# Four PSUM banks for the combining products, and a new order of the spreading products and the gather

### What is the reference?

```python
gate = (one_hot(g_idx, N_GROUPS)[:, :, None] * (p_g_top[:, 0, None, None] * w_inner[:, None, :]))
out = jnp.zeros_like(h)                                       # h: 256 tokens x 1024
for g in range(N_GROUPS):                                     # 4 groups of 8 experts
    a = jnp.einsum('td,edf->tef', h, w_gate[g])               # 1024 -> 512
    u = jnp.einsum('td,edf->tef', h, w_up[g])
    hid = jax.nn.silu(a) * u * gate[:, g, :, None]
    out = out + jnp.einsum('tef,efd->td', hid, w_down[g])     # 512 -> 1024
```

### What was edited?

The four groups of combining products get a bank each, 6, 7, 0 and 1, and no longer wait for the addition of an earlier group; the gather, which also uses banks 0 and 1, waits for all four additions in return. The spreading products move from behind the up product to behind the gate product and the combining (in a layer's first pair: behind the gate product). The gather of the next pair, which stood behind the transposes of the activations, is cut in two: the first half (bank 0) stands ahead of the transposes, the second (bank 1) behind. On DVE the making of the next pick and the copy of `spread` move ahead of `hidden`.

```diff
+COMB_BANK = [6, 7, 0, 1]
...
                         xh = xr[:, t, 512 * h:512 * (h + 1)]
-                        dve.tensor_tensor(xh, xh, ps[:, 6 + h, :], ALU.add).then_inc(comb_added, 1)
+                        dve.tensor_tensor(xh, xh, ps[:, COMB_BANK[g], :], ALU.add).then_inc(comb_added, 1)
...
                         add_pair(r - 1)
-                    hidden(r)
                     dve.wait_ge(spread_psum, r + 1)
                     if not last:
                         make_pick(p + 1)
                     spread_out(r)
+                    hidden(r)
                     if not last:
                         gathered(r + 1)
...
-                def gather(r):
-                    pe.wait_ge(pick_ready, r + 1)
-                    for k in range(2):
-                        for j in range(KD // 2):
-                            c = 4 * k + j
-                            last = group(ps[:, k, P * j:P * (j + 1)],
-                                         [(hn[:, t, P * c:P * (c + 1)], pick[:, t, :].bitcast(F32)) for t in range(TT)])
-                        last.then_inc(gather_psum, 1)
+                def gather(r, k):
+                    if k == 0:
+                        pe.wait_ge(pick_ready, r + 1)
+                    for j in range(KD // 2):
+                        c = 4 * k + j
+                        last = group(ps[:, k, P * j:P * (j + 1)],
+                                     [(hn[:, t, P * c:P * (c + 1)], pick[:, t, :].bitcast(F32)) for t in range(TT)])
+                    last.then_inc(gather_psum, 1)
...
                         done_c.then_inc(gu_psum, 1)
-                        if i == 0 and not first:
-                            combine(r - 1, p)
-
-                    if first:
-                        pe.wait_ge(gate_ready, l + 1)
-                    for t in range(TT):
-                        group(ps[:, 4, P * t:P * (t + 1)], [(pick[:, t, :], ident_r[:, :])])
-                    group(ps[:, 4, T:T + 4],
-                          [(pick[:, t, :], gate_parts[:, t, bass.ds(2 * p, 2), :].rearrange("p e k -> p (e k)"))
-                           for t in range(TT)]).then_inc(spread_psum, 1)
+                        if i == 0:
+                            if first:
+                                pe.wait_ge(gate_ready, l + 1)
+                            else:
+                                combine(r - 1, p)
+                            for t in range(TT):
+                                group(ps[:, 4, P * t:P * (t + 1)], [(pick[:, t, :], ident_r[:, :])])
+                            group(ps[:, 4, T:T + 4],
+                                  [(pick[:, t, :], gate_parts[:, t, bass.ds(2 * p, 2), :].rearrange("p e k -> p (e k)"))
+                                   for t in range(TT)]).then_inc(spread_psum, 1)
+
+                    if not last:
+                        if not first:
+                            pe.wait_ge(comb_added, 4 * r)
+                        gather(r + 1, 0)
                     pe.wait_ge(hid_ready, r + 1)
                     for f in range(KF):
                         last_t = nc.tensor.transpose(ps[:, 2, P * f:P * (f + 1)], hid[:, P * f:P * (f + 1)], ident[:, :])
                     last_t.then_inc(hidT_psum, 1)
                     if not last:
-                        gather(r + 1)
+                        gather(r + 1, 1)
...
                     pe.wait_ge(down_sb, 2 * r + 2)
                     for g in range(4):
                         t, h = g // 2, g % 2
-                        if g >= 2:
-                            pe.wait_ge(comb_added, 4 * r + (g - 1))
-                        group(ps[:, 6 + h, :], [(spread[:, P * t:P * (t + 1)], part[h])
+                        group(ps[:, COMB_BANK[g], :], [(spread[:, P * t:P * (t + 1)], part[h])
```

More of the change, by code:

```diff
@@ L1428, in pair @@
                     if first:
-                        gather(r)
+                        gather(r, 0)
+                        gather(r, 1)
                     pe.wait_ge(gather_sb, 2 * r + 1)
```

### What did one profiled run look like?

The page is one execution under the profiler, slowest core; times in us unless marked ns, Lnnn a source line. Parts: engine busy times, 40 slices in busy tenths (PEclk is TensorE's granted clock), DMA queues, the critical chain, the costliest instruction groups (busy, mean ns, idle before and its releaser), DMA issues.

```text
span 1426.7 us, 18686 instructions
## 1 busy us (share of the span) xinstructions
PE 1324.2 (93%) x7201; PEld 778.7 (55%) x7201; DVE 563.0 (39%) x1048; ACT 334.5 (23%) x518; POOL 70.9 (5%) x62
## 2 busy tenths in 40 slices
PE   4989997999999999999959999979999999999997
PEld 3878996444444444444348799954444444444442
DVE  5767774122222222222267676732222222222322
ACT  4446531111111111111144465211111111111111
POOL 1430000000000000000015200000000000000000
PEclk9999997999999999999979999979999999999999
DMA  7542449898899999999745334579979999999995
GB/s 228 182 177 73 190 182 383 347 421 352 351 422 422 422 422 422 422 422 422 322 167 180 137 119 177 228 308 421 421 283 422 422 422 422 422 422 422 423 421 223
DMA packets 88462, 465.22 MB, mean 326 GB/s; under 512 B 11075, under 2 KB 12117, under 8 KB 39253
## 3 DMA queue, kind: packets, MB, share of 16 engines
q1 hardware_dynamic: 88404, 464.43, 80.4%
HBM read 463.36 MB, written 1.05 MB: 326 GB/s over the span
## 4 chain that ended last, share of the span: by engine, by line
issue 61%; PE 31%; POOL 3%; DVE 2%; POOLq 2%; ACT 0%; DVEq 0%
PE ps L1423 16%; PE ps L1473 8%; PE ps L1181 7%; POOL rstd L503 3%; POOLq L502 2%; DVE qkT L1062 1%; PE ps L1460 1%; DVE xr L1085 1%; DVE xr L1092 0%; PE ps L1369 0%; DVE hn L718 0%; ACT hT L618 0%; ACT qkd_split L634 0%; ACT qkT L629 0%; POOLq L500 0%
## 5 line engine op out<-in xcount | busy, mean ns | idle before, releaser
L1423 PE MATMUL ps<-ring,qkd 128*64 128x512 f32 x1824 | 403.0, 594 | 0.0
L1423 PEld LDWEIGHTS ps<-ring,qkd 128*64 128x64 f32 x1824 | 128.5, 137 | 254.6 <-issue 254.6
L1473 PE MATMUL ps<-ring,qkT 128*64 128x512 f32 x992 | 219.9, 595 | 1.5 <-ACT qkT L629 1.5
L1195 PE MATMUL ps<-ring_split 128*128 128x256 f32 (+1 forms) x448 | 153.8, 343 | 1.8 <-DVE ring_split L742 1.2
L1085 DVE TENSOR_TENSOR xr<-xr,ps 128x512 f32<-128x512 f32 x120 | 77.1, 684 | 188.3 <-PE ps L1181 188.3
L1196 PE MATMUL ps<-ring_split 128*128 128x256 f32 (+1 forms) x448 | 148.3, 331 | 0.0
L1197 PE MATMUL ps<-ring_split 128*128 128x256 f32 (+1 forms) x448 | 148.1, 331 | 0.0
L1473 PEld LDWEIGHTS ps<-ring,qkT 128*64 128x64 f32 x992 | 68.5, 137 | 128.8 <-issue 125.2
L728 DVE TENSOR_TENSOR ring_split<-ring,ring_split 128x2048 fp32r<-128x2048 f32 (+1 forms) x60 | 127.5, 2144 | 5.0 <-ACT ring_split L531 5.0
L1076 DVE SCALAR_TENSOR_TENSOR qkT_split<-ps,slot_gate,qkd_split 128x512 fp32r<-128x512 f32 x64 | 48.0, 751 | 205.0 <-ACT qkd_split L634 205.0
L1181 PE MATMUL ps<-pT_split,hn 128*128 128x128 f32 x1024 | 123.6, 280 | 0.9 <-DVE pT_split L1046 0.9
(11 more groups left out here) (233 smaller groups left out, 1254.6 us busy)
## 6 DMA issues: line engine op xcount, KB each, us to landing
ring<-in_w_exp_down_dram SPq DMA_DIRECT2D x62, 2048.0 KB, 13.0
ring<-in_w_exp_gate_dram SPq DMA_DIRECT2D x58, 2048.0 KB, 15.0
ring<-in_w_exp_up_dram SPq DMA_DIRECT2D x56, 2048.0 KB, 15.0
ring<-in_w_in_dram SPq DMA_DIRECT2D x20, 2048.0 KB, 7.8
qkT<-in_w_exp_gate_dram SPq DMA_DIRECT2D x4, 2048.0 KB, 13.8
ring<-in_w_o_dram SPq DMA_DIRECT2D x4, 2048.0 KB, 8.4
vq<-in_w_exp_up_dram SPq DMA_DIRECT2D x4, 2048.0 KB, 15.3
ring<-in_w_diff_out_dram SPq DMA_DIRECT2D x2, 2048.0 KB, 7.5
```

The lines of the kernel that those rows point to most:

```text
L1195: mm(out_ap, a_hi, b_hi, start=(i == 0), stop=False)
L1423: last = mm(ps[half, bank, :], a[:, half], b[e], start=(i == 0), stop=(i == len(parts) - 1))
L1473: done = mm(ps[half, 4 + h, :], hidT[:, f, half], w[:, e, c, 512 * h:512 * (h + 1)], start=(f == 0), stop=(f == KF - 1))
```

### What were the times without the change?

| | before |
|---|---|
| device time, median of 3 (lowest to highest) | 1433.24 us (1428.33 to 1434.1) |
| profiled execution: its time, and its span | 1428.38 us, 1426.7 us |
| granted TensorE clock, mean share of full speed | 0.977 |
| busy share of the span: PE, PEld, DVE, ACT | 93%, 55%, 39%, 23% |
| DMA: moved, mean rate over the span | 465.22 MB, 326 GB/s |
| of it written to HBM (the output) | 1.05 MB |
| costliest group: gate and up products (L1423), 1824 x 594 ns | 403.0 us |

### What was predicted before the run?

The weight stream at 422 GB/s was taken to bound the changed kernel, leaving each layer its lead plus an earlier start: 10 us and 11 or 12, about 21 us off, for 1412 us, range 1399 to 1423.

### What happened to the run time?

New time over old: 0.9866, so faster.

| | before | after |
|---|---|---|
| device time, median | 1433.63 us (4 runs, 1428.33 to 1434.1) | 1413.04 us (4 runs, 1412.43 to 1414.05) |
| profiled execution: its time, and its span | 1428.38 us, 1426.7 us | 1412.97 us, 1411.2 us |
| granted TensorE clock, mean share | 0.977 | 0.974 |

The ratio is 0.9866, with a 95% interval of 0.9848 to 0.9884: 20.6 us less by the medians, between 16.6 and 21.8 by the interval. The two traced executions are 15.5 us apart in span. (The thirteen runs of the kernel before in this study lie between 1427.07 and 1434.26 us, and its traced one is near the quick end.)

A forecast was written before the change was run, and what follows sets the result against it.

The forecast's parts named there:

- two holes: TensorE, each pair: combining before the up product, 0.9 us less; the transposes' wait for the activations, 0.63 us, gone.
- The full gain without a bound: Experts on TensorE: about 1.4 us less a pair, 45 us over 32 pairs, giving 1388 us if nothing else bounds.
- The spreading products only move: Spreading products on TensorE: they change place in the pair, with no saving counted for them.
- The rate and the bound: Experts' weight transfers: DMA flat at 422 GB/s, so a pair's 12.58 MB takes 29.8 us, more than TensorE's 29.07.
- The stream's earlier start: Before each layer's full stretch of transfers: four pairs quicker by 1.4 us bring its start some 5 us forward.
- The lead: End of each layer: last chunk lands about 5 us before its use in the second layer, somewhat more in the first.
- the sum of the layers: Gain over both layers: 10 us in the second and 11 or 12 in the first, about 21 us.
- The way to be slower: TensorE waiting at each chunk loses clock: mean 0.90, about 31 us a pair, kernel about 1450 us; slower by over 0.5% 0.04.

### Why was the prediction right, and which terms were off?

It said that the change removes two holes on TensorE, some 45 us in all, and that the weight stream lets through only about 21 us of that, for 1412 us. The kernel took 1413.04 us.

**The main cause is shown.** The change takes 1.58 us out of a pair of experts (29.07 to 27.49 us), and the stream, at 422 GB/s, needs 29.84 us for a pair's 12.58 MB. Once the chunks loaded ahead are used up, TensorE waits: 18.9 us at the second gate and up chunks of the last six pairs in each layer, where the kernel before waited for none, and late pairs take 29.84 us. With a quarter of the later pairs' bytes left out, the changed kernel took 1384.26 us, 28.8 less, with no such wait, while the same cut left the kernel before at 1432.03 us, as it was. So the change is worth 47.9 us to TensorE, and with all the bytes 28.8 of them do not come out. The stream keeps nearly all of these; in the traced execution 1.7 us went to a lower clock at the very end.

**The full gain without a bound** was put at 45 us, by 1.4 us a pair. Its own two holes, 0.9 and 0.63 us, add up to 1.5 us a pair, or 49 us. Measured with the bytes cut: 47.9 us, and 1.58 us a pair. The two holes were sized wrongly in opposite ways. Four banks alone saved 0.69 us a pair where 0.9 was said: eight products of full width took 2.04 us with the hand-over to the next product, not the 1.8 that the rate of the gate products gives. The new order alone saved 0.86, where 0.63 was said. "The spreading products only move" was not right: behind the up product 1.23 us passed from their first start to that of the transposes, 0.60 us besides the 0.63 of the hole, and behind the combining they added only 0.34.

**The rate and the bound** held: 422 GB/s before and after, and 29.8 us a pair computed against 29.84 measured. The Trainium skill, in the page "HBM Reference", section "Specifications (TRN2)", gives some 358 GB/s of HBM per core as effective and says under its table that a core streaming alone measures about 425. The trace, with one core at work, stands by the second number; at the first one, as an estimate, a pair would need 35 us and the kernel before would have been waiting for transfers, which it was not.

**The stream's earlier start** (quicker pairs free their places sooner, and the transfers come to their flat rate sooner) was put at 5 us a layer and measured 5.0 and 4.2 us, by when the last chunk landed.

**The lead** was the mis-sized term: how long a layer's last chunk lies ready before the product reads it, which is what a faster TensorE can still use up at the layer's end. Prediction: about 5 us in the second layer and somewhat more in the first, "whose full stretch is shorter"; 11 or 12 us less the earlier start leave 6 to 7 there. The first layer's stretch was not shorter: before the change the rate stood flat for 341 us in both (from about 362 to the landing at 702.8 us, and from about 1068 to 1409.1 us). The down product read that chunk first at 707.1 and 1413.7 us, so the lead was 4.3 us in the first layer and 4.6 in the second. In the first layer of the changed kernel all of it is used up: the chunk lands at 698.06 us and is read at 698.11, and the product stops a little for it, 7.33 us in place of 7.09 at a granted clock of 1.00. This brought 4.2 us, and not 6 to 7. In the second layer only 3.0 us came of it, because 1.7 us went to a lower clock at the very end: the last down product took 8.78 us and not 7.09, and the granted clock was 0.57 from 1393 to 1397 us. At the pace of the kernel before it would have read the chunk at 1396.6 us, by estimate (3.48 us after its start), just ahead of the landing at 1396.8.

**So the sum of the layers** in the traced executions is 9.2 and 7.2 us, 16.4 in place of 21, and 15.5 in span, as the mixer of the second layer took 0.7 us more. By the medians the gain is 20.6 us. The 5 us between come from the start of the sum: the prediction subtracted from the median 1433.24 us, but the traced execution of the kernel before took 1428.38 us. The times go with the clock: of thirteen executions of the kernel before, the four up to 1428.7 us have a mean granted clock of 0.977 to 0.979, and the nine from 1431.4 us on 0.973 to 0.975, as have the four of the changed kernel. No execution near 1434 us was traced, so where in it the clock fell stays open. That 1412 came within 1.1 us of the measured time is partly luck: a gain that was 5 us too large for the trace met a starting time that was 5 us above it.

**The way to be slower**, a loss of granted clock from the waits, did not come: in a pair with both waits the clock is 1.00 throughout. Its 1450 us did not follow from its 31 us a pair either: 1.93 us more in each of 32 pairs would be 62 us, near 1495. The Trainium skill, in the page "TensorE: Matmul & The Clock Gate", section "A second HAM failure mode: psum-queue depth-cycling", tells of a kernel whose short idle stretches between groups of products made the clock fall and rise again; here waits of 1.40 and 0.24 us in each late pair did not. The dip at the very end is no work of the transfers: the kernel before with a quarter of the bytes left out, which waits for no chunk, shows it as well (a last down product of 8.78 us).

### What carries over to other kernels?

Before adding up what removed holes save, set the stage's new period beside the time its bytes take at the rate where the DMA already runs flat: here 27.49 us against 29.84, and a stage in which no engine waited for a transfer turned into one in which TensorE waits in the last six pairs of each layer. Where the two are close, the gain is not the holes but what is loaded ahead, plus what the stream can start sooner. Read that lead from the trace in every layer, from the last part's landing to the first product that reads it: it was 4.3 and 4.6 us here, where a rate per slice had suggested 6 to 7 and 5. To see what a change is worth to an engine apart from the stream, leave out some of the bytes in both versions and compare those.

### What did the runs show of the hardware?

- Here a wait cost more than the idle time listed for it. A late pair lists 1.40 + 0.24 = 1.64 us of idle time, but takes 29.84 - 27.49 = 2.35 us more, and TensorE shows 28.14 us busy for the same 145 products that take 27.49 without a stop. Over the kernel, 18.9 us are listed, and with a quarter of the later pairs' bytes left out the time was 28.8 us shorter (27.3 in span, of which 1.7 are the clock at the end). The 0.24 us at the last chunk of the first layer are listed nowhere.
- Where a small block of products stood changed its price: the four spreading products took 0.60 us behind the up product, ahead of the idle time of 0.63 us, and 0.34 us between other products of full width.
- The clock can fall in the last pair of a layer, which has no gather to do and leaves TensorE idle twice around the transposes. In the windows view the changed kernel, and then, in a fence of its own, the kernel before with a quarter of the later pairs' bytes left out, each at the end of the second layer:

```profile
1393.00:1397.00 4.00, 3.85 (x10) 1.21 (x12) 0.00 (x0) 0.02 (x1) 0.00 (x0) 0.57 0.47 197
1397.00:1402.00 5.00, 5.00 (x25) 1.62 (x22) 0.75 (x1) 0.71 (x2) 0.00 (x0) 1.00 0.00 0
```

```profile
1407.00:1413.00 6.00, 4.61 (x20) 1.80 (x18) 1.71 (x4) 0.60 (x1) 0.00 (x0) 0.78 0.00 0
```

The length of the idle time does not tell when. With some 1.15 and 0.76 us the clock fell in this last pair, but it stayed at 1.00 in the first layer of the same execution, and the changed kernel with fewer bytes took 7.09 us for the down product in both layers. With some 0.63 and 0.76 us the kernel before took 7.09 us in both layers, and the kernel with nothing but the four banks changed 8.79 and 8.78. What tells the two kinds apart was not tried.
